# Giving x and memory also by columns at the start of a two-block transformer kernel

## What was changed

The host's wrapper also hands over x and memory by columns (`turned`), each another 1 MB, and the transposes of both are gone; x and memory by rows are still loaded, for the sums of squares and, x, for the residual. x by columns comes in four pairs of tiles: the first on ScalarE's DMA queue, the others between the pieces of chunks 0 and 2. Chunk 1 is not issued before piece 1 of chunk 0 has landed, chunk 2 not before piece 3. Chunk 2 (the third) is cut by quarters between x's tiles. x by rows follows chunk 3, memory's loads follow chunk 5. Memory's sums of squares move from one place to two places among the pairs of the stick-breaking heads.

```diff
+WARM = 2
...
-        self.mqT, self.mkT = sb(L0, [128, 4, T]), sb(L0, [128, 4, T])
+        mq_ = sb(L0, [128, 8, T])
+        self.mqT, self.mkT = mq_[:, 0:4, :], mq_[:, 4:8, :]
...
+        self.xT, self.memT = fxk_, mq_
...
-        for j in range(n):
-            for h in range(2):
-                w.wait_ge(*after("hi of", "x", 0, h))
+        for j in range(n + 1):
+            for h in range(2 if j < n else 0):
+                w.wait_ge(*after("hi of", "x", j))
                 w.wait_ge(*after("hi", 0, j))
                 e.matmul(o[h], x(j, h)[0], whi[:, js[j]], start=j == 0, stop=False)
-        for j in range(n):
-            for h in range(2):
-                w.wait_ge(*after("lo", 0, j))
-                e.matmul(o[h], x(j, h)[0], wlo[:, js[j]], start=False, stop=False)
-        for h in range(2):
-            w.wait_ge(*after("off", "x", 0, h))
-            for j in range(n):
-                t = e.matmul(o[h], x(j, h)[1], whi[:, js[j]], start=False, stop=False)
+            for h in range(2 if j > 0 else 0):
+                w.wait_ge(*after("lo", 0, j - 1))
+                e.matmul(o[h], x(j - 1, h)[0], wlo[:, js[j - 1]], start=False, stop=False)
+            for h in range(2 if j > 0 else 0):
+                w.wait_ge(*after("lo of", "x", j - 1))
+                t = e.matmul(o[h], x(j - 1, h)[1], whi[:, js[j - 1]], start=False, stop=False)
         t.then_inc(*summed(("used", 0)))
...
+    x, ready = normed("x")
     w.wait_ge(*after("zeros"))
     warm(2, 512)
+    warm(WARM, 128)
+    gemm_first(x)
+    for c in range(1, 4):
+        gemm(c, x, ready)
+    thin(4, 6, "x")
     w.wait_ge(*after("ident"))
-    x, ready = normed("x")
-    turn_raw("x", m.X, 0, lambda h: ("ld x", h, 0))
-    warm(2, 128)
-    gemm_first(x)
-    gemm(1, x, ready, (0,))
-    turn_raw("x", m.X, 1, lambda h: ("ld x", h, 1))
-    gemm(1, x, ready, (1,))
-    for c in (2, 3):
-        gemm(c, x, ready)
     for h in range(2):
         w.wait_ge(*after("off", "sbqk", 0, h))
         turn4(("sb", 0, h), m.fxv[:, h, :])
-    thin(4, 6, "x")
     gemm(5, x, ready)
     for h in range(2):
         w.wait_ge(*after("off", "sbqk", 1, h))
         turn4(("sb", 1, h), m.stg0[:, h, :])
-    for c in range(2):
-        turn_raw("m", m.memx, c, lambda h: ("mem",), ((7, 6), (None, None))[c])
-        gemm(6, x, ready, (c,))
+    gemm(6, x, ready)
...
+    e.dma_start(m.xT[:, 0:2, :], xt_d.rearrange("p (k t) -> p k t", t=T)[:, 0:2, :]).then_inc(
+        *book.counter("d_t0", 16)(("ld turned", "x", 0), ("ld turned", "x", 1)))
...
-        w.wait_ge(*(after("ld", 0, j) if c == 0 else after("ld", c)))
+        w.wait_ge(*(after("ld", c, j) if c < 3 else after("ld", c)))
...
-    def split_gained(tag, g, c, h, buf):
-
-        w.wait_ge(*after("on", tag, c, h))
-        p = bank(tag, c, h)
-        for j in range(4):
-            k = 4 * c + j
-            t = copy(buf[0][:, k, half(h)], p[:, j * 128:(j + 1) * 128], m.cst(g)[:, k:k + 1])
-        t.then_inc(*rounded(("hi of", tag, c, h)))
+    def split_gained(tag, src, g, c, buf):
+
+        for k in range(4 * c, 4 * c + 4):
+            w.wait_ge(*after("ld turned", tag, k))
+            copy(buf[0][:, k, :], src[:, k, :], m.cst(g)[:, k:k + 1]).then_inc(*rounded(("hi of", tag, k)))
+            if tag == "x":
+                cut(2 * c, k % 4)
...
-    split_gained("x", "gmix", 0, 0, m.HT)
-    cut_by_piece(0)
+    w.wait_ge(*after("half"))
+    copy(m.cols("table", n=1), m.half[:, 0:1])
+    w.wait_ge(*after("ident"))
+    split_gained("x", m.xT, "gmix", 0, m.HT)
     cut_by_piece(1)
+    split_gained("x", m.xT, "gmix", 1, m.HT)
+    cut(3)
     w.wait_ge(*after("warm", 128))
-    for h in range(2):
-        square_sum(("x", 0, h), m.X[:, h, col4(0)], m.cols("ss", "x", 0, n=2)[:, h:h + 1])
-    cut(2)
-    for h in range(2):
-        w.wait_ge(*after("ld x", h, 1))
-        square_sum(("x", 1, h), m.X[:, h, col4(1)], m.cols("ss", "x", 1, n=2)[:, h:h + 1])
-    for h in range(2):
-        split_gained("x", "gmix", 1, h, m.HT)
-    cut(3)
+    w.wait_ge(*after("ld x"))
+    for c in range(2):
+        for h in range(2):
+            square_sum(("x", c, h), m.X[:, h, col4(c)], m.cols("ss", "x", c, n=2)[:, h:h + 1])
     cut(4)
...
-    w.wait_ge(*after("mem"))
-    for c in range(2):
-        for h in range(2):
-            square_sum(("m", c, h), m.memx[:, h, col4(c)], m.cols("ss", "m", c, n=2)[:, h:h + 1])
...
-    for c in range(2):
-        for h in range(2):
-            split_gained("m", "gmem", c, h, m.mT)
+    split_gained("m", m.memT, "gmem", 0, m.mT)
     cut(8)
+    split_gained("m", m.memT, "gmem", 1, m.mT)
...
+    def memory_squares(c):
+        for h in range(2):
+            square_sum(("m", c, h), m.memx[:, h, col4(c)], m.cols("ss", "m", c, n=2)[:, h:h + 1])
...
     stick_out(0)
+    w.wait_ge(*after("mem"))
+    memory_squares(0)
     stick_soft(1)
...
     stick_exp(3)
+    memory_squares(1)
...
+    def split_gained(tag, src, g, c, buf):
+        for k in range(4 * c, 4 * c + 4):
+            if tag == "x":
+                cut(2 * c, k % 4)
+            w.wait_ge(*after("hi of", tag, k))
+            t = e.scalar_tensor_tensor(out=buf[1][:, k, :], in0=src[:, k, :], scalar=m.cst(g)[:, k:k + 1],
+                                       in1=buf[0][:, k, :].bitcast(F32), op0=ALU.mult, op1=ALU.subtract)
+            t.then_inc(*rests(("lo of", tag, k), *([("off", tag, c, 0), ("off", tag, c, 1)] if k % 4 == 3 else [])))
...
-    w.wait_ge(*after("on", "x", 0, 1))
-    for j in range(4):
-        t = e.tensor_scalar(m.HT[0][:, j, half(1)], bank("x", 0, 1)[:, j * 128:(j + 1) * 128], m.cst("gmix")[:, j:j + 1],
-                            None, ALU.mult)
-    t.then_inc(*out(("hi of", "x", 0, 1)))
-    cut_by_piece(0)
-    for h in range(2):
-        split_gained("x", "gmix", 0, h, m.HT)
+    split_gained("x", m.xT, "gmix", 0, m.HT)
     cut_by_piece(1)
-    cut(2)
-    for h in range(2):
-        split_gained("x", "gmix", 1, h, m.HT)
+    split_gained("x", m.xT, "gmix", 1, m.HT)
     for c in range(3, 6):
         cut(c)
...
-    w.wait_ge(*after("ld", 1))
+    w.wait_ge(*after("ld", 2, 3))
     e.dma_start(m.C[:, FIRST:MASK0], c_d[:, FIRST:MASK0]).then_inc(*consts(("consts",)))
-    e.dma_start(m.memx[:], mem_d.rearrange("o (h p) d -> p (o h) d", p=128)).then_inc(*mem(("mem",)))
     e.dma_start(m.mask_stage, c_d[:, MASK0:LATE0]).then_inc(*masks(("ld masks",)))
-    load_gain(G_MLP)
-    load_gain(G_NSA)
     w.wait_ge(*after("half"))
     r = rms("x")
     w.wait_ge(*after("rms", "x"))
     times(("half rms x",), m.cols("rh", n=2), r, 0.5)
-    rms("m")
+    w.wait_ge(*after("ld", 5))
+    e.dma_start(m.memT[:], memt_d.rearrange("p (k t) -> p k t", t=T)).then_inc(
+        *memt(*[("ld turned", "m", k) for k in range(8)]))
+    e.dma_start(m.memx[:], mem_d.rearrange("o (h p) d -> p (o h) d", p=128)).then_inc(*mem(("mem",)))
+    load_gain(G_MLP)
+    load_gain(G_NSA)
...
+    rms("m")
     for h in range(2):
         head_factor(("mkv", 0, h), 4, 1.0 / 128, EPS, "m")
...
+    def load_turned(k0, k1):
+        src = xt_d.rearrange("p (k t) -> p k t", t=T)
+        e.dma_start(m.xT[:, k0:k1, :], src[:, k0:k1, :]).then_inc(*pieces[k0](*[("ld turned", "x", k) for k in range(k0, k1)]))
...
-    load_x(0)
...
+                if j == 2:
+                    load_turned(2, 4)
                 e.dma_start(m.raw[:, 0, js], src[:, js]).then_inc(*first[j](("ld", 0, j)))
             continue
-        if c == 2:
-            load_x(1)
+        if c in (1, 2):
+            w.wait_ge(*after("ld", 0, 2 * c - 1))
+            for j in range(2):
+                js = slice(2 * j * wd, (2 * j + 2) * wd)
+                if c == 2:
+                    load_turned(4 + 2 * j, 6 + 2 * j)
+                e.dma_start(m.raw[:, c, js], src[:, js]).then_inc(
+                    *first[2 * c + 2 + j](("ld", c, 2 * j), ("ld", c, 2 * j + 1)))
+            continue
         before = c - R_RAW
         if before in PLAIN:
             w.wait_ge(*after("used", before))
         elif before >= 0:
             w.wait_ge(*after("cut", before))
         e.dma_start(m.raw[:, c % R_RAW, 0:n * wd], src).then_inc(*slots[c % R_RAW](("ld", c)))
+        if c == 3:
+            w.wait_ge(*after("ld", 2, 3))
+            e.dma_start(m.X[:], x_d.rearrange("o (h p) d -> p (o h) d", p=128)).then_inc(*whole(("ld x",)))
...
+def turned(x):
+    return np.ascontiguousarray(x[0].T.reshape(8, 128, T).transpose(1, 0, 2).reshape(128, 8 * T))
```

More of the change, by code:

```diff
@@ L144 @@
     "rounded", "scalar_out", "rests", "vector_out", "pool_out",
-    "d_i", "d_f0", "d_f1", "d_f2", "d_f3", "d_x00", "d_x10", "d_x01", "d_x11", "d_w0", "d_w1", "d_w2", "d_o00", "d_o10", "d_o01", "d_o11",
+    "d_i", "d_f0", "d_f1", "d_f2", "d_f3", "d_f4", "d_f5", "d_f6", "d_f7", "d_t0", "d_t1", "d_t2", "d_t3", "d_x", "d_n", "d_w0", "d_w1", "d_w2", "d_o00", "d_o10", "d_o01", "d_o11",
     "d_c", "d_m", "d_k", "d_l", "d_g0", "d_g1", "d_p0", "d_p1", "d_p2", "d_p3", "d_p4")
```

(41 more changed lines are left out.)

## The program it belongs to

```python
def rmsnorm(x, g):
    xf = x.astype(jnp.float32)
    y = xf * lax.rsqrt(jnp.mean(xf * xf, axis=-1, keepdims=True) + EPS)
    return (y * g.astype(jnp.float32)).astype(x.dtype)

def first_block(x, mem, g_mix_norm, g_mem_norm, w_in, ...):
    h = rmsnorm(x, g_mix_norm[l])
    proj = jnp.einsum('bsd,de->bse', h, w_in[l])
    sb_q, sb_k, sb_v, fx_q, fx_k, fx_v, f_logit, m_q, gate_logit = split_columns(proj, SPLITS)
    o_sb = stick_breaking_attention(...)     # 8 heads, taken in four pairs
    ...
    mh = rmsnorm(mem, g_mem_norm[l])
    mkv = jnp.einsum('bmd,de->bme', mh, w_mem_kv[l])
    mk, mv = split_columns(mkv, (D_MEM, D_MEM))
    ...
    x = x + jnp.einsum('bsd,de->bse', merged, w_out[l])
    ...
```

## Where the time went without the edit

| what | before |
|---|---|
| median of three executions | 1111.51 us (1111.3 to 1112.45) |
| the profiled execution's own time | 1111.53 us |
| its span in the profile | 1109.7 us |
| TensorE matmuls busy | 1100.1 us, 99%, 5883 instructions |
| VectorE busy | 624.7 us, 56% |
| ScalarE busy | 585.0 us, 53% |
| TensorE busy in 0 to 5, 5 to 10, 10 to 15, 15 to 20, 20 to 25 us | 3.56, 3.32, 4.96, 5.00, 4.51 us |
| TensorE busy in 25 to 30, 30 to 40, 40 to 50 us | 5.00, 10.00, 10.00 us |
| DMA, mean rate in the first five stretches of 5 us | 151, 319, 418, 412, 419 GB/s |

### Profiler output for the unedited kernel

How to read it: one execution, slowest core, us unless ns; L and a number is a source line. 1 busy time by engine, 2 the same in 40 slices (tenths; PEclk the granted TensorE clock), 3 DMA queues, 4 the chain that set the end, 5 groups by cost and what they waited for, 6 DMA issues and landing times.

```text
span 1109.7 us, 14201 instructions
## 1 busy us (share of the span) xinstructions
PE 1100.1 (99%) x5883; PEld 929.8 (84%) x5883; DVE 624.7 (56%) x705; ACT 585.0 (53%) x923; POOL 137.8 (12%) x200
## 2 busy tenths in 40 slices
PE   8999999999999999999999999999999999999998
PEld 6877888888999988888779888888889888888887
DVE  5554644567655545456667765555457767555542
ACT  6878554444455534346567364444347855444431
POOL 1022201110232100122310010000004300000000
PEclk9999999999999999999999999999999999999999
DMA  9543433455644455535131255555543345555451
GB/s 339 198 145 141 158 147 121 149 186 190 224 176 183 177 202 190 193 127 187 60 129 62 82 192 185 187 189 171 190 151 137 112 152 190 190 190 190 171 177 69
DMA packets 28528, 183.30 MB, mean 165 GB/s; under 512 B 3488, under 2 KB 3872, under 8 KB 8352
## 3 DMA queue, kind: packets, MB, share of 16 engines
q1 hardware_dynamic: 26928, 177.52, 44.6%
q0 software_dynamic: 1536, 4.87, 1.3%
HBM read 181.34 MB, written 1.05 MB: 164 GB/s over the span
## 4 chain that ended last, share of the span: by engine, by line
PE 93%; DVE 2%; ACT 2%; DMA 1%; SPq 0%; issue 0%; ACTq 0%; DVEq 0%
PE ps L584 23%; PE ps L587 23%; PE ps L586 23%; PE ps L564 6%; PE ps L726 3%; PE ps L707 3%; PE ps L638 3%; PE ps L639 3%; PE ps L637 3%; DVE t L1836 1%; PE ps L952 1%; ACT t L1240 1%; DMA t<-in_w 1%; ACT t L1237 1%; PE ps L696 1%; PE ps L794 0%
## 5 line engine op out<-in xcount | busy, mean ns | idle before, releaser
L1836 DVE TENSOR_TENSOR t<-t 128x2048 fp32r<-128x2048 f32 (+7 forms) x284 | 414.1, 1473 | 340.5 <-ACT t L1240 338.6
L1240 ACT ACTIVATE t<-t 128x2048 fp32r<-128x2048 f32 (+5 forms) x235 | 330.8, 1426 | 277.2 <-PE ps L587 238.0
L584 PE MATMUL ps<-t 128*128 128x512 f32 (+2 forms) x1178 | 465.1, 395 | 1.1 <-DVE t L1836 0.6
L587 PE MATMUL ps<-t 128*128 128x512 f32 (+2 forms) x1178 | 457.4, 388 | 0.0
L586 PE MATMUL ps<-t 128*128 128x512 f32 (+2 forms) x1178 | 457.1, 388 | 0.0
L587 PEld LDWEIGHTS ps<-t 128*128 128x128 f32 x1178 | 221.1, 188 | 45.6
L584 PEld LDWEIGHTS ps<-t 128*128 128x128 f32 x1178 | 221.4, 188 | 44.4 <-DVE t L1836 1.2
L586 PEld LDWEIGHTS ps<-t 128*128 128x128 f32 x1178 | 221.5, 188 | 42.8 <-DVE t L1836 0.7
L2528 POOL TENSOR_TENSOR t<-t 128x32 f32<-128x32 f32 (+8 forms) x108 | 92.1, 864 | 532.6 <-ACT t L1237 461.9
L1237 ACT ACTIVATE t<-ps,t 128x256 f32<-128x256 f32 (+4 forms) x216 | 95.8, 451 | 92.8 <-DVE t L1998 46.1
L564 PE MATMUL ps<-t 128*128 128x128 f32 (+2 forms) x651 | 92.9, 272 | 0.1
(11 more groups left out here) (108 smaller groups left out, 544.5 us busy)
## 6 DMA issues: line engine op xcount, KB each, us to landing
t<-in_w SPq DMA_DIRECT2D x157, 1024.0 KB, 4.8
t<-in_w SPq DMA_DIRECT2D x8, 512.0 KB, 3.5
t<-in_w SPq DMA_DIRECT2D x5, 768.0 KB, 4.0
t<-in_g POOLq DMA_DIRECT2D x4, 512.0 KB, 7.2
t<-in_w SPq DMA_DIRECT2D x2, 640.0 KB, 3.9
t<-in_x SPq DMA_DIRECT2D x4, 256.0 KB, 5.6
t<-in_w SPq DMA_DIRECT2D x4, 256.0 KB, 5.5
t<-in_mem POOLq DMA_DIRECT2D x1, 1024.0 KB, 8.5
```

The lines of the kernel that those rows point to most:

```text
L584: e.matmul(o, sh, wh, start=k0 + j == 0, stop=False)
L587: t = e.matmul(o, sl, wh, start=False, stop=last and j == n - 1)
L1240: return e.activation(o, src, ACT.Copy, scale=scale)
L1836: return e.tensor_tensor(o, a, b, op)
```

## Timing with the edit

The edit hardly moved the run time (-0.27%).

The kernel after takes 1108.7 us (median of ten executions, 1107.62 to 1110.38) against 1111.45 us before (ten, 1111.03 to 1112.45): a ratio of 0.9973, 95% interval 0.9965 to 0.9981, or 2.75 us less.

A forecast was written before the change was run, and what follows sets the result against it. TensorE, busy in 99% of the span, was taken to bound the kernel; start 3.8 plus memory's transposes 2.1 minus memory's sums 0.2 gave 5.7 us less, so 1105.8 us, range 1103.3 to 1109.0.

The forecast's parts named there:

- the account of the start: Start until chunk 2: nothing turned, first pieces land near 4.7 us, chunk 2 at 17.7 instead of 21.48 us, 3.8 us gained.
- TensorE bounds the kernel, and memory's transposes give 2 x 1.03 = 2.1 us: TensorE busy in 99% of the span; removing memory's sixteen transposes from a full stretch saves 2.1 us.
- The first product near 6 us: Start: the first true product, at 7.93 us before, begins near 6 us as first pieces have less in front.
- Chunk 2 at 17.0 us, or at 17.7 us where the splitting holds it: 3.8 us: Start: chunk 2, at 21.48 us before, could start at 17.0 us; ScalarE's and VectorE's splitting may hold it until 17.7.
- Memory's sums among the heads cost 0.2 us: Stick-breaking heads: sums push 1.3 us into ScalarE between pairs; slack of 1.28 us nearly covers it; 0.2 us charged.
- x by rows behind the weights should hide: Loads: x's own megabyte now follows the weights and should hide; no time was charged for it.
- The slower way: Start: pieces land near 7 us, held chunks some 6 us late, chunk 2 past 25 us, 1114 us; slower: 0.05.

The follow-up runs named there:

- first profile: Profile of the kernel after, unchanged, of its execution of 1110.38 us, the longest of ten; the kernel's median is 1108.7 us.
- second profile: The kernel after, unchanged, profiled once more; the profiled execution took 1108.87 us.
- memory's half alone: Kernel before with memory also by columns, its 16 transposes gone, its sums two and two, x still turned on the chip: 1109.66 us, ratio 0.9983.

## Afterwards

### Why the prediction was right in direction and too large in one term

The time fell by 2.75 us, from 1111.45 to 1108.7 us; 5.7 us had been forecast. It lies within the range given, 1103.3 to 1109.0 us, but only 0.3 us below its upper end: the width of the range covers it, not the account of the start. The fall has two reasons. The main one: 16 transposes of memory left a stretch where TensorE had no gap; with that part alone the kernel before took 1109.66 us, 1.9 us less. The rest, 0.6 to 0.9 us, is an earlier start, which had been forecast at 3.8 us.

The start is the time until chunk 2. The weights come in chunks of 1 MB, numbered from 0, each of four pieces; ScalarE and VectorE split them, and x's tiles, before TensorE can use them.

- *TensorE bounds the kernel, and memory's transposes give 2 x 1.03 = 2.1 us.* Right: 1.9 us measured with that part alone.
- *The first product near 6 us.* Right: 5.75 us, 2.2 us earlier than before.
- *Chunk 2 at 17.0 us, or at 17.7 us where the splitting holds it: 3.8 us.* This step failed; the term measured 0.6 us. Chunk 2 started at 20.86 us. The step let the splitting run on loads that land in time, and put the wait for them at nothing. ScalarE waited 4.4 us for loads, 3.75 us of it until chunk 1's first half landed at 12.82 us, and all that it and VectorE did behind that, up to VectorE's last rest at 20.81 us, came later by it. In another execution of the same kernel that half landed at 11.76 us, but ScalarE then waited until the last half of chunk 2 had landed at 17.89 us: again 4.4 us of waiting, and chunk 2 at 20.70 us. Without these waits the splitting would have been done near 16.5 us (an estimate: 20.86 less 4.4 us), so it was the loads that were left out, not the splitting that was mis-sized.
- *Why the loads were late.* Only in part because they are held. The diff issues chunk 1 only when piece 1 of chunk 0 has landed, and chunk 2 when piece 3 has. In four executions of kernels with these two waits the DMA moved 274, 305, 317 and 326 GB/s from 8 to 14 us, against 413 GB/s before; with only the two waits taken out, 407 GB/s, chunk 2 at 19.94 us, and 1107.42 us. So the waits meant to bring the first pieces forward cost 0.9 us by the profiled executions and 1.3 us by the medians, of the 3.2 us by which chunk 2 missed 17.7 us. Without them ScalarE still waited 4.0 us for loads, 2.1 us of it for x's third tile, and chunk 1's first half came at 11.91 us, in the midst of the 10.83 to 12.82 us seen with them. Why the loads need that long at 407 GB/s stays open.
- *What else kept chunk 2 back.* It waits for the rest of its fourth x tile before it touches the first. With each tile waited for by itself, the idle time before chunk 2 was gone and the time was 1107.21 us, though loads that landed earlier in that execution have a share in this. That chunk 3's bytes are what delays chunk 2 was tried and not found: with chunk 3 held until chunk 2 had landed, chunk 2's last half came at 17.18 us, where three executions without this had 16.72 to 17.98 us, chunk 2 started at 20.00 us, and the time was 1109.4 us.
- *Memory's sums among the heads cost 0.2 us.* They cost nothing measurable: the two in front of the pair took 1.4 us of ScalarE (1.3 us had been said), the slack before TensorE's read shrank from 1.28 to 0.31 us, and no new wait appeared there.
- *x by rows behind the weights should hide.* It does so in the kernel after. It is close: with chunk 2 taken by single tiles, x by rows landed at 24.71 us, and 1.70 us of what had been won was lost before chunk 5; with chunk 3 held back it landed at 26.30 us and cost 0.41 us there.
- *The slower way (pieces landing near 7 us, the held chunks 6 us late, 1114 us).* The first piece and x's first tiles landed before 5 us, so its condition failed; its mechanism, chunks late because they are held, is there, at 0.9 to 1.3 us.

The Trainium skill (DMA: Bandwidth & Descriptors, Rules for kernel authors) asks for transfers of 1 MiB or more for the highest bandwidth, and, to overlap loads with compute, to issue a DMA early and to wait on its semaphore late. On the first the runs here differ: without the two waits, loads of 256 and 512 KB with the next ones queued behind them kept 407 GB/s from 8 to 14 us; the only one of 1 MB in that stretch was issued at 12.33 us. On the second the times agree: 1108.7 us with the issue held back, 1107.42 us without.

### What to carry to other kernels

A wait that keeps a load from being issued until an earlier one has landed gives the earlier one the engines, but it can also leave the queue dry while the landing is reported (here 57 GB/s and less for 1.5 us, with chunk 3 held behind chunk 2); read the DMA rate of that stretch before and after, and don't forecast with the old rate. A forecast of a start needs a time for each landing, not only for the first. Work taken out of a stretch where the bounding engine has no gap is worth its duration; work taken out of a stretch that waits for loads is worth only what the loads allow, and the landing of the last one that the cutting engine needs, plus all that this engine then does in order, gives the time. A group that waits for its last member when it needs only the first is found by comparing the times at which the members are ready.

### What the runs showed of the hardware

*The end of a load trails.* With nothing queued behind it, a load's rate fell to 57, 41 and 8 GB/s in three successive half microseconds, and the load that waits for it was issued at 17.18 us, some 1.7 us after the rate had sunk. The trace read here doesn't say which engines were late. The Trainium skill (DMA: Bandwidth & Descriptors, Why a DMA increments its semaphore by 16 and not by 1) says that a DMA's engines finish independently and that only the full count means that all data has landed; the trickle agrees with that.

*The clock fell once in the profiles.* In the first profile of the kernel after, TensorE had been idle for 2.02 us before chunk 2 (at 20.70 us). Some 1.3 us after it went on, the granted clock fell, to 0.50 between 22 and 24 us (windows of the first profile, then of the second):

```profile
22.00:24.00 2.00, 2.00 (x6) 1.60 (x5) 1.68 (x1) 1.00 (x3) 0.00 (x0) 0.50 1.07 423
```

```profile
22.00:24.00 2.00, 2.00 (x11) 1.65 (x10) 1.58 (x1) 0.55 (x2) 0.00 (x0) 1.00 1.08 427
```

That is 1.2 GHz in place of 2.4 GHz: six matmuls in 2 us instead of eleven. The eight transposes behind chunk 5 then started at 42.45 us, 1.5 us later than in the second profile, where TensorE had been idle for 1.22 us and 1.08 us and kept its clock. Of the ten executions only this one reports a mean clock below 1.000, 0.998. The idle time alone does not tell when it falls: in the kernel without the two waits TensorE had been idle for 2.23 us before 10.72 us and kept 1.00. Nor is it this kernel's alone: 0.998 is also reported by two of twenty executions of the kernel before (1112.64 and 1113.11 us) and by two of ten of it with memory's half alone (1110.6 and 1110.77 us). What sets it off is not shown.
